# Moving the weight sums of the seven-product units from GpSimd to VectorE in an eight-core streaming-encoder block

### What is the reference?

```
def swiglu(h, w_gu, w_down):
    gu = h @ w_gu
    g, u = jnp.split(gu, 2, axis=-1)
    return (jax.nn.silu(g) * u) @ w_down

h = adaln_pre(x, g_norm[0], shift[:, 0], scale[:, 0])             # x: (1, 1024, 1024) float32
x = x + 0.5 * (1.0 + gate[:, 0]) * swiglu(h, w_ffn1_in, w_ffn1_out)   # 1024 -> 2 * 2816 -> 1024
...   # mixer: chunked attention and a short convolution
...   # a second SwiGLU of the same form
x = rms_norm(x, g_final)
```

### What does the change do?

The four `tensor_tensor` instructions that make a unit's weight sums are issued by DVE instead of GpSimd. Sums 0 and 1 stand in DVE's stream right behind the low half of the unit's block 0, sum 2 behind that of block 1, sum 3 behind that of block 3. Operands, buffers, their reuse and the semaphore counted by them stay as they were.

```diff
-            def weight_sums(G):
-
-                b, done = UNIT[G], 4 * (G - PLAIN)
-                gate, up = BLOCKS[b][0], BLOCKS[b + 5][0]
-                (a11, a12), (a21, a22) = ([raw_slot(c)[:, e * BW:(e + 1) * BW] for e in range(2)] for c in (gate, up))
-                s1, s2, s3, s4 = (w[:] for w in wsum)
-                pool.wait_ge(*loaded(gate))
-                pool.wait_ge(*loaded(up))
-                for j, (dst, x0, x1, f) in enumerate(((s1, a21, a22, ALU.add), (s2, s1, a11, ALU.subtract),
-                                                      (s3, a11, a21, ALU.subtract), (s4, a12, s2, ALU.subtract))):
-                    if G > PLAIN:
-                        pool.wait_ge(*lo_of(BLOCKS.index((None, j), UNIT[G - 1])))
-                    if j in (1, 3):
-                        pool.wait_ge(wsum_done, done + j)
-                    nc.gpsimd.tensor_tensor(dst, x0, x1, f).then_inc(wsum_done, 1)
-
-
-            pool.wait_ge(hf_done, KD)
-            G_sum = PLAIN
             for G in range(KF):
-                while G_sum < KF and UNIT[G_sum] + 1 - BRING <= UNIT[G] + (3 if G < PLAIN else 9):
-                    weight_sums(G_sum)
-                    G_sum += 1
                 g = G - max(a for a in PART0 if a <= G)
...
                 dve.wait_ge(*hi_of(n))
                 nc.vector.tensor_tensor(lo, source(n), hi.bitcast(F32), ALU.subtract).then_inc(lo_dve, 1)
+                for at, sums in ((0, (0, 1)), (1, (2,)), (3, (3,))):
+                    if n - at in UNIT[PLAIN:]:
+                        for j in sums:
+                            weight_sum(UNIT.index(n - at), j)
+
+            def weight_sum(G, j):
+
+                b, done = UNIT[G], 4 * (G - PLAIN)
+                gate, up = BLOCKS[b][0], BLOCKS[b + 5][0]
+                (a11, a12), (a21, a22) = ([raw_slot(c)[:, e * BW:(e + 1) * BW] for e in range(2)] for c in (gate, up))
+                s1, s2, s3, s4 = (w[:] for w in wsum)
+                dst, x0, x1, f = ((s1, a21, a22, ALU.add), (s2, s1, a11, ALU.subtract), (s3, a11, a21, ALU.subtract),
+                                  (s4, a12, s2, ALU.subtract))[j]
+                dve.wait_ge(*loaded(gate))
+                dve.wait_ge(*loaded(up))
+                if G > PLAIN:
+                    dve.wait_ge(*lo_of(BLOCKS.index((None, j), UNIT[G - 1])))
+                if j in (1, 3):
+                    dve.wait_ge(wsum_done, done + j)
+                nc.vector.tensor_tensor(dst, x0, x1, f).then_inc(wsum_done, 1)
```

### What did one profiled run look like?

The page is one execution under the profiler, slowest core; times in us unless marked ns, Lnnn a source line. Parts: engine busy times, 40 slices in busy tenths (PEclk is TensorE's granted clock), DMA queues, the critical chain, the costliest instruction groups (busy, mean ns, idle before and its releaser), DMA issues.

```text
span 727.2 us, 10688 instructions; the slowest of 8 cores (714.0 to 727.2 us)
## 1 busy us (share of the span) xinstructions
PE 686.2 (94%) x4086; PEld 640.3 (88%) x4086; DVE 583.9 (80%) x771; ACT 332.3 (46%) x527; POOL 252.5 (35%) x161
## 2 busy tenths in 40 slices
PE   1599989999999999999999999999999998999995
PEld 1589989999999999999999999998888787888884
DVE  4898989899788989889768997586436988877775
ACT  4536512445313542245422443364445457876672
POOL 0006424462334534365224531521037621122232
PEclk9999999999999999999999999999999999888887
DMA  8985535325534454533544437158615469999920
GB/s 243 320 255 170 172 116 196 124 88 195 182 119 146 173 174 145 174 120 141 185 155 147 152 100 249 59 150 291 216 58 166 151 211 332 345 309 345 324 103 29
DMA packets 37345, 133.18 MB, mean 183 GB/s; under 512 B 4369, under 2 KB 4881, under 8 KB 37168
## 3 DMA queue, kind: packets, MB, share of 16 engines
q1 hardware_dynamic: 28944, 102.63, 42.7%
q10 hardware_dynamic: 8064, 29.36, 12.2%
q0 software_dynamic: 288, 0.52, 0.2%
HBM read 131.45 MB, written 0.52 MB: 181 GB/s over the span
## 4 chain that ended last, share of the span: by engine, by line
PE 76%; DVE 12%; issue 4%; DMA 3%; ACT 1%; SPq 1%; POOL 0%; ACTq 0%; POOLq 0%; DVEq 0%
PE pair L1442 72%; DVE w_lo L978 5%; DMA raw<-weights 3%; DVE ada L987 1%; PE pair L1736 1%; DVE op_lo L1153 1%; DVE ada_ring L987 1%; PE pair L1704 1%; DVE h_f L1027 1%; PE pair L1729 1%; DMA ada_ring<-w_ada 1%; ACT w_hi L653 1%; SPq L497 0%; PE pair L1814 0%; SPq L501 0%
## 5 line engine op out<-in xcount | busy, mean ns | idle before, releaser
L978 DVE TENSOR_TENSOR w_lo<-raw,w_hi 128x512 fp32r<-128x512 f32 (+1 forms) x200 | 228.6, 1154 | 63.0 <-ACT w_hi L653 61.4
L653 ACT CAST w_hi<-raw 128x512 fp32r<-128x512 f32 (+1 forms) x212 | 171.2, 817 | 160.7 <-PE pair L1442 124.0
L1442 PE MATMUL pair<-op_hi,w_hi 128*128 128x320 f32 x600 | 187.8, 313 | 10.0 <-DVE op_lo L1034 3.6
L1442 PE MATMUL pair<-op_lo,w_hi 128*128 128x320 f32 x600 | 186.5, 311 | 0.0
L1442 PE MATMUL pair<-op_hi,w_lo 128*128 128x320 f32 x600 | 186.5, 311 | 0.0
L1442 PEld LDWEIGHTS pair<-op_hi,w_hi 128*128 128x128 f32 x600 | 113.5, 189 | 13.4 <-DVE b_lo L1034 5.3
L1442 PEld LDWEIGHTS pair<-op_lo,w_hi 128*128 128x128 f32 x600 | 113.6, 189 | 0.0
L1442 PEld LDWEIGHTS pair<-op_hi,w_lo 128*128 128x128 f32 x600 | 113.6, 189 | 0.0
L1442 PE MATMUL pair<-hid_hi,w_hi 128*128 128x320 f32 (+2 forms) x352 | 109.9, 312 | 2.5 <-DVE sil L1109 2.4
L1442 PE MATMUL pair<-hid_hi,w_lo 128*128 128x320 f32 (+2 forms) x352 | 109.4, 311 | 0.0
L1442 PE MATMUL pair<-hid_lo,w_hi 128*128 128x320 f32 (+2 forms) x352 | 109.3, 311 | 0.0
(11 more groups left out here) (185 smaller groups left out, 913.2 us busy)
## 6 DMA issues: line engine op xcount, KB each, us to landing
raw<-weights SPq DMA_DIRECT2D x164, 512.0 KB, 7.0
ada_ring<-w_ada ACTq DMA_DIRECT2D x56, 512.0 KB, 4.2
ada<-w_ada SPq DMA_DIRECT2D x10, 512.0 KB, 8.0
ada_ring<-w_ada SPq DMA_DIRECT2D x6, 512.0 KB, 11.4
bias<-bias_rows SPq DMA_DIRECT2D x8, 320.0 KB, 8.7
x<-xw SPq DMA_DIRECT2D x3, 640.0 KB, 8.2
row<-rows SPq DMA_DIRECT2D x1, 1536.0 KB, 16.5
x<-xw SPq DMA_DIRECT2D x2, 320.0 KB, 11.1
```

The lines of the kernel that those rows point to most:

```text
L653: nc.scalar.copy(block_part(w_hi, n, 0, width(n)), source(n)).then_inc(hi_done, 1)
L978: nc.vector.tensor_tensor(lo, source(n), hi.bitcast(F32), ALU.subtract).then_inc(lo_dve, 1)
L1442: mm = nc.tensor.matmul(dst, a, b, start=first and i == 0, stop=read_between or (last and i == 2), skip_group_check=read_between)
```

### What were the times without the change?

| | |
|---|---|
| time, median of 3 runs (lowest to highest) | 729.16 us (728.72 to 729.41) |
| profiled execution: its own time / span in the trace, slowest core | 729.15 us / 727.2 us |
| PE busy | 686.2 us, 94% of the span |
| DVE busy | 583.9 us, 80% |
| ACT (ScalarE) busy | 332.3 us, 46% |
| POOL (GpSimd) busy | 252.5 us, 35% |
| chain of waits that ended last | PE 76%, DVE 12%, issue 4%, DMA 3% |
| `w_lo<-raw` on DVE, 200 instructions, all shapes | 228.6 us, mean 1154 ns |
| `w_lo<-wsum` on DVE, 72 instructions, 128x512 | 74.8 us, mean 1044 ns |

### What happened to the run time?

New time over old: 1.0058, so slower.

The kernel with the change takes 732.95 us (median of 10 runs, 732.51 to 734.64) against 729.01 us before (median of 10, 728.38 to 730.21): slower, by a ratio of 1.0058 with a 95% interval of 1.0044 to 1.0071. The profiled execution of after took 733.94 us, its span is 732.1 us. DVE's busy time fell from 583.9 to 579.2 us, GpSimd's from 252.5 to 127.9 us.

What follows compares the result with a forecast made beforehand. PE was taken to bound the stage where the change acts. Its removed wait of 2.0 to 2.4 us plus 1.3 of clock gave 3.5 us, less 0.2 at the third part's end: 725.9 us, range 723.6 to 729.6.

Steps and rivals of the forecast that it cites:

- GpSimd's first weight sums slow the four DVE subtractions: Before PE's wait at the first part's end: subtractions of 9.73 us should take at most 6.5, 3.2 less.
- PE's wait of 2.0 to 2.4 us: First part's end, 98 to 100 us: PE's wait for DVE's last plain-unit product goes, saving 2.0 to 2.4 us.
- the clock then stays up: The two stretches after the first part's end: without the fall to 0.83 and 0.50, another 1.3 us come back.
- DVE's busy time hardly rises: Later 18 units: four sums each add some 47 us on DVE, offset by faster instructions with GpSimd mostly idle.
- the ring of ten split weight blocks: Later units: the ring of ten blocks covers small delays of the weights; no loss subtracted for it.
- The term put at nothing: Later units: small delays of the weights, taken as covered by the ten blocks, with no time subtracted.
- a few tenths go at the end of the third part: Third part's end: sums 0 to 2 stand ahead of the last hidden tile; 0.2 us subtracted.
- The strongest way to the other side: Two later part ends: DVE, blocked in order, comes late, costing 7.0 us against 3.5 gained; 732.7 us; slower overall given 0.11.

### Why was the prediction wrong?

The prediction was 725.9 us, in a range of 723.6 to 729.6; the kernel took 732.95 us, 0.58% more than before (0.44 to 0.71%).

The main cause of the loss: in the later parts DVE's in-order stream became longer than PE's work, 12.91 us for a unit of which PE needs 12.32, and it starts two of the parts later. DVE is then late with the sums of PE's partial products, and PE waits for the bank that the first of these sums (`ub`) frees: 11 waits of 5.4 us in total, up to 1.2 each, against 2 of 0.3 us before. In the records of PE's weight loads it is 8.8 us in 12 waits, against 0.8 in 2, and the same to 0.2 us on all eight cores. The 3rd to 5th parts of the first feed-forward lose 8.4 us.

The stream is that long because of the place of the sums together with their number. With all sums still on DVE, but made one or two blocks earlier, the stream of a unit is 12.06 us, PE's matmuls wait for nothing in the later parts and the kernel takes 723.03 us, 9.9 less than the change. With the sums left at their places but 64 of 512 columns wide, which leaves most of each sum out, it takes 723.6 us, although DVE then waits for ScalarE for 28.9 us, more than the 17.9 in the change. So neither the waits without the work nor the work without the waits cost PE anything here.

Point by point:

- That GpSimd's first weight sums slow the four DVE subtractions ahead of PE's wait: right. They take 6.40 us without those sums, against 9.73 with them and at most 6.5 forecast, and DVE's product behind them starts 4.4 us earlier, counted from their start. The measure for the forecast was a DVE product of 640 columns, 0.81 us, which reads one input from PSUM; a subtraction of that size from SBUF takes 0.82 us with GpSimd idle, so the measure held. The speed-up agrees with the Trainium skill, SBUF — State Buffer, section "Who interferes with whom": a DVE instruction with two SBUF inputs contends with a GpSimd instruction that reads SBUF.
- That PE's wait of 2.0 to 2.4 us at the end of the first part goes, that the clock then stays up, and that this gives 3.5 us: right. On the slowest core the clock is 1.00 in the two stretches behind the gap, which had 0.83 and 0.50. From DVE's product of the third plain unit to the first update of `x` the kernel takes 22.20 us in the median of the eight cores, 25.74 before: 3.5 less. On the slowest core it is 2.8 less, as PE waits 1.4 us there for the low half of the last hidden tile (0.5 to 0.7 on the others), which now stands behind three new sums: it starts 6.09 us behind the product, 4.30 before. The prediction had looked only at the product, not at what follows it in DVE's stream. With only the first seven-product unit's sums on DVE the whole kernel gains 0.4%, 1.9 to 3.9 us.
- That DVE's busy time hardly rises: right, it fell from 583.9 to 579.2 us. But the prediction took from it that the later units have room, and that does not follow.
- That the ring of ten split weight blocks covers small delays, so that the later units cost nothing and one part end 0.2 us: this is the step that failed. The ring does cover late weights: from 130 to 480 us PE waits for none. It does not cover the sums of PE's partial products, which stand in the same stream behind the weights, and which PE needs within the unit. The term put at nothing came to 8.4 us. DVE's waits, 0.95 us a unit, were not counted: 0.21 where sum 1 waits for sum 0, and twice 0.37 where DVE waits until ScalarE has cast a sum just made. Nor was a further 1.38 us, by which GpSimd's subtraction for a hidden tile, which the change leaves on GpSimd, stretches one low half on DVE in most units.
- That a few tenths go at the end of the third part: right. PE waits 0.3 us there for the hidden tile.
- The strongest way to the other side was put at 732.7 us, by a DVE blocked in order behind ScalarE's high halves and its own sums. That it came within 0.3 us of the time is luck. The blocked stream was right, its place was not: two part ends of 3.5 us each were forecast, and the waits lie in eleven of the eighteen seven-product units, with the longest at the beginnings of two parts.

The loss divides as follows. With the 14 modulation sums inside the units cut to 64 of 1024 columns, and all else as in the change, the kernel takes 727.56 us: 5.4 us of the 9.9 between the change and the sums made earlier are the length of the units. That edit shortened DVE's stream in two ways at once, by the work left out and by moving a low half out of the way of GpSimd's subtraction; they were not tried apart. Most of the other 4.5 us lies in the 3rd and 5th parts, which are together 4.4 us longer than PE needs: PE's weight loads wait 1.5 us for `ub` at the first unit of each (1.23 in the matmuls), 0.4 for ScalarE's copy `u` at each, and 0.5 at the end of the third. At the beginning of these parts DVE takes 4.82 us from the last update of `x` to the unit's first sum, against 2.60 before. The trace divides the difference into 1.20 us for two weight sums and 1.02 of waiting for ScalarE; which of the two would have been enough was not tried.

The margin was thin before, too, and the timeline of before shows it: DVE's first sums of two neighbouring units are 12.79 us apart there, also over PE's 12.32.

```profile
229.58 0.48 DVE L1102 TENSOR_TENSOR u<-pair,u 128x320 f32<-128x320 f32 x1
...
242.37 0.48 DVE L1102 TENSOR_TENSOR u<-pair,u 128x320 f32<-128x320 f32 x1
```

From 130 to 480 us DVE spends 43.8 us on weight sums with the change, and its low halves of 128x512 take 120.8 us (151 of them) where they took 158.0 (153). So 37 of the 43.8 us come back from what DVE no longer loses beside GpSimd. But before, DVE began the third part 2.2 us earlier, and PE did not wait for `ub` in it. I read from this that the earlier start covered a lag of 0.47 us a unit; that was not tried by itself.

### What carries over to other kernels?

Whether an in-order engine has room is not read from its busy share, but from one period: lay its stream of one unit, waits and hold-ups by other engines included, beside the time that the bounding engine needs for that unit (here 12.91 beside 12.32 us). An instruction whose result another engine turns around for the same stream belongs a step or two ahead of its use, with independent work between; made one or two blocks earlier, each behind a different block, the same sums turned a loss of 3.9 us into a gain of 6. And when something is moved into a stream, look at everything behind it that the bounding engine waits for, not only at the consumer of what is moved.

### What did the runs show of the hardware?

- GpSimd's subtraction from SBUF holds DVE up for most of its length: in the kernel with the change, a low half of 128x512 that takes 0.68 us alone took 2.06 when it started 0.28 us behind one of 1.79 us on GpSimd. A DVE weight sum cut to 64 columns took 1.60 us beside such a subtraction and 0.22 alone: 1.38 us more, as much as for 512 columns. DVE's sums of PE's partial products, which read one input from PSUM, took 0.47 to 0.49 us with GpSimd busy or idle.

In the kernel with the change, GpSimd's timeline and then DVE's:

```profile
240.46 1.79 POOL L571 TENSOR_TENSOR hid_lo<-sil,hid_hi 128x640 fp32r<-128x640 f32 x1 [61.04 <-ACT hid_hi L734]
...
240.74 2.06 DVE L956 TENSOR_TENSOR w_lo<-wsum,w_hi 128x512 fp32r<-128x512 f32 x1
```

DVE's instruction ends 0.55 us behind GpSimd's, not far from its own length, as if it had waited for it.

- Before the change PE stood still for 2.35 to 2.39 us at the end of the first part on each of the eight cores. On six of them the granted clock then fell to 0.50, which is 1.2 GHz; on the other two it stayed at 1.00. With the change, where the gap at that place is 0.5 to 1.4 us and the longest later one 1.2, it stayed at 1.00 on all eight. From DVE's product of the third plain unit to the first update of `x` five of the cores with the fall took 25.60 to 25.90 us, and a core without it 24.80, so there the fall cost 0.8 to 1.1 us beyond the gap. (The other two cores also waited longer for the hidden tile: 27.06 us with the fall, 26.08 without.)
